# Late query blocks of the first tile: loaded in the middle of the second tile's mixer, and one more in layer three

### Which function is being tuned?

```python
def peer_ffn(xn, w_query, sub_keys, expert_u, expert_v):
    q = (xt @ w_query).reshape(T, PEER_HEADS, 2, QUERY_HALF)
    s = jnp.einsum('thpd,hpnd->thpn', q, sub_keys).astype(jnp.float32)
    s_top, i_top = lax.top_k(s, PEER_TOPK)
    cand = s_top[:, :, 0, :, None] + s_top[:, :, 1, None, :]
    cand_idx = i_top[:, :, 0, :, None] * N_KEYS + i_top[:, :, 1, None, :]
    g_s, sel = lax.top_k(cand, PEER_TOPK)
    idx = jnp.take_along_axis(cand_idx, sel, axis=-1)
    g = jax.nn.softmax(g_s, axis=-1)
    u = jnp.take(expert_u, ic, axis=0)
    a = jnp.einsum('td,thkd->thk', xc, u)
    w = gc * jax.nn.gelu(a, approximate=False)
    v = jnp.take(expert_v, ic, axis=0)
    return jnp.einsum('thk,thkd->td', w, v)
```

### What does the change do?

In layer two q2 and q3, and in layer three also q3, are loaded once into kept places (q2 after the mixer's c0, q3 after u0; in layer three q3 after the mixer's q). They stay there for both tiles. The first tile's product with such a block is put into the second tile's mixer: after the gates of the convolution, and in layer three after the rotary step. The second tile's own product with it comes after its norm, with its other queries. Each product has its own load of keys, where two steps of layer two shared one before.

```diff
 def queries(s):
-    late = SHARED[layer(s)]
-    both = [(b, (s - 1, s)) for b in late] if tile(s) else []
-    return both + [(b, (s,)) for b in range(4) if b not in late]
+    return [b for b in range(4) if tile(s) or b not in LATE[layer(s)]]
...
+    def late(n):
+
+        for b in LATE[layer(s)][n:n + 1] * tile(s):
+            put("ACT", "take", f"q{b}", US["take"], asked(s - 1, b), step=s - 1)
+            picked(s - 1, b)
+            best(s - 1, b)
...
-        x = out_products(put("DVE", "gates", "b", US["gates"], conv, product("b1", first)))
+        f = put("DVE", "gates", "b", US["gates"], conv, product("b1", first))
+        late(0)
+        late(1)
+        x = out_products(f)
     else:
...
         rope = put("DVE", "rope", "moba", US["rope2"], kept)
+        late(0)
         turned("moba_q", rope)
...
-SHARED = [(), (2, 3), ()]
-KEPT = [[(0, "out0"), (1, "c0")],
-        [(0, "out1"), (1, "u0"), (2, "q")],
+LATE = [(), (2, 3), (3,)]
+LOAD_LATE = {(3, "u1"): 2, (3, "b0"): 3, (5, "lat"): 3}
+KEPT = [[(0, "out0"), (1, "c0"), (1, "q2")],
+        [(0, "out1"), (1, "u0"), (1, "q3"), (2, "q"), (2, "q3")],
         [(0, "q0"), (1, "c1"), (2, "k")],
...
     for s in range(STEPS):
...
             if name[0] != "q" or len(name) != 2:
                 block(s, name)
+            if (s, name) in LOAD_LATE:
+                b = LOAD_LATE[s, name]
+                block(s, f"q{b}")
+                out.append(("keys", s - 1, str(b), 0))
...
-        for b, _ in queries(s):
-            block(s, f"q{b}")
+        for b in queries(s):
+            if b not in LATE[layer(s)]:
+                block(s, f"q{b}")
             out.append(("keys", s, str(b), 0))
```

More of the change, by code:

```diff
@@ L254, in window, with asked, picked, best @@
         return out_products(turned("win_o1", end), begun=2)
+    def asked(step, b):
+        return products([(step, f"q{b}")], (step, "copy", "ffn1", 0))[0]
+    def picked(step, b):
+        put("PE", "key", f"key{b}", US["key"], (step, "take", f"q{b}", 0), step=step)
+    def best(step, b):
+        names = halved_top(step, b)
+        for name in names:
+            top = (step, "key", f"key{b}", 0)
+            for kind in ("topA", "topB", "topC"):
+                for j, us in enumerate(US[kind]):
+                    exp = [(step, "gate_exp", name, 0)] if (kind, j) == ("topC", 3) else []
+                    us = us / 2 + 0.1 if len(names) > 1 else us
+                    top = put("DVE", kind, name, us, top, *exp, part=j, step=step)
+                    if (kind, j) == ("topB", 2):
+                        put("ACT", "gate_exp", name, US["gate"] / len(names), top, table="exp", step=step)
+    def late(n):
[3 more added lines that the diff above has]
+            best(s - 1, b)
     first = normed("mix", (s - 2, "X", "", 0) if s >= TILES else ("x", s))
@@ L297, in dense @@
         put("PE", "gain", "final", US["gain"], last)
[L299 to L317, removed]
+    for i, b in enumerate(queries(s)):
         if s == 0 and i > 0:
-            picked(*todo[i - 1])
-        made = products([(step, f"q{b}") for step in steps], *[(step, "copy", "ffn1", 0) for step in steps])
+            picked(s, b - 1)
+        made = asked(s, b)
         if i == 1 and s == 0:
-            best(*todo[0])
-        for step, mm in zip(steps, made):
-            put("ACT", "take", f"q{b}", US["take"], mm, step=step)
+            best(s, b - 1)
+        put("ACT", "take", f"q{b}", US["take"], made)
         if i > 0 and s > 0:
-            picked(*todo[i - 1])
+            picked(s, b - 1)
         if i > 1 or i == 1 and s > 0:
-            best(*todo[i - 1])
-    picked(*todo[-1])
-    best(*todo[-1])
+            best(s, b - 1)
+    picked(s, queries(s)[-1])
+    best(s, queries(s)[-1])
     if s == 1:
-        put("DVE", "angles", "", US["angles"], (s, "topC", "3", 3), (s, "topC", "1", 3))
+        put("DVE", "angles", "", US["angles"], (s, "topC", "3", 3))
         put("ACT", "angles", "", 0.8, (s, "angles", "", 0), table="sin")
@@ L380, in loaded_for @@
 def loaded_for(s, name):
-    if kept_place(layer(s), name):
-        return TILES * layer(s)
-    if name in [f"q{b}" for b in SHARED[layer(s)]]:
+    if name in [f"q{b}" for b in LATE[layer(s)]]:
         return TILES * layer(s) + 1
-    return s
+    return TILES * layer(s) if kept_place(layer(s), name) else s
 def last_use(s, name, j):
@@ L426 @@
 KEYS = [(s, int(b)) for what, s, b, _ in LOADS if what == "keys"]
[L427 to L438, removed]
 def before_load(what, s, name, j):
@@ L586, in kept_apart @@
         if kind == "take" and name[0] == "q" and len(name) == 2:
-            m = KEY_USES.index((s, int(name[1])))
+            m = KEYS.index((s, int(name[1])))
             if m >= 2:
-                return done.get((KEY_USES[m - 2][0], "key", f"key{KEY_USES[m - 2][1]}", 0))
+                return done.get((KEYS[m - 2][0], "key", f"key{KEYS[m - 2][1]}", 0))
         return 0.0
@@ L614, in ready @@
             if kind == "key":
-                m = keys_of(s, int(name[3:]))
+                m = KEYS.index((s, int(name[3:])))
                 if ("keys", m) not in loaded:
@@ L629, in load_ready @@
             m = KEYS.index((s, int(name)))
-            return done.get((keys_last(m - 2)[0], "key", keys_last(m - 2)[1], 0)) if m >= 2 else 0.0
+            return done.get((KEYS[m - 2][0], "key", f"key{KEYS[m - 2][1]}", 0)) if m >= 2 else 0.0
         return 0.0
@@ L1056, in _ @@
                     if m >= 2:
-                        sp.wait_ge(sc_done.sem, sc_done.count(*keys_last(m - 2)))
+                        sp.wait_ge(sc_done.sem, sc_done.count(KEYS[m - 2][0], f"key{KEYS[m - 2][1]}"))
                     sp.dma_start(kbuf[:, m % 2, :], keys[layer(s), int(name)]).then_inc(k_in[m % 2], 16)
@@ L1282, in sub_keys @@
                 b = int(name[3:])
-                u, m = KEY_USES.index((s, b)), keys_of(s, b)
+                m = KEYS.index((s, b))
                 sc_free(s, name)
@@ L1288, in sub_keys @@
                     mm = nc.tensor.matmul(sc_bank(s, name)[:, j * P:(j + 1) * P],
-                                          queryT[:, u % 2, j * P:(j + 1) * P],
+                                          queryT[:, m % 2, j * P:(j + 1) * P],
                                           kbuf[:, m % 2, j * P:(j + 1) * P], start=True, stop=True)
@@ L1344, in take @@
                 if name[0] == "q" and len(name) == 2:
-                    u = KEY_USES.index((s, int(name[1])))
+                    u = KEYS.index((s, int(name[1])))
                     if u >= 2:
-                        act.wait_ge(sc_done.sem, sc_done.count(KEY_USES[u - 2][0], f"key{KEY_USES[u - 2][1]}"))
+                        act.wait_ge(sc_done.sem, sc_done.count(KEYS[u - 2][0], f"key{KEYS[u - 2][1]}"))
                     dst = queryT[:, u % 2, :]
```

### Where does the old version spend its time?

One profiled execution on the slowest core, in us unless ns is written; L12 is line 12 of the kernel. 1 busy time (PEld: TensorE's weight loads), 2 busy tenths in 40 slices (PEclk: granted clock), 3 DMA queues, 4 the chain that ended last, 5 costly groups with the idle time before them and its releaser, 6 DMA issues.

```text
span 2345.4 us, 21032 instructions
## 1 busy us (share of the span) xinstructions
PE 1862.2 (79%) x6238; PEld 949.1 (40%) x6238; DVE 1667.1 (71%) x3572; ACT 934.9 (40%) x2670; POOL 907.6 (39%) x772
## 2 busy tenths in 40 slices
PE   8988878777977678977777778887877788787786
PEld 5544344522743236643323333632333355322222
DVE  3388777878857777677777756778875767774445
ACT  3244673335223332233443552335364523543333
POOL 0143445335523453332345423244543433444342
PEclk8999999999999889998999889899989989999999
DMA  7199999999999999989999999999999999999997
GB/s 307 75 421 420 421 421 421 421 421 410 422 421 420 420 409 420 420 345 422 421 422 421 421 419 421 420 419 406 419 414 422 411 420 420 420 419 422 421 421 300
DMA packets 134247, 945.01 MB, mean 403 GB/s; under 512 B 15678, under 2 KB 15862, under 8 KB 20726
## 3 DMA queue, kind: packets, MB, share of 16 engines
q0 software_dynamic: 110592, 805.36, 82.9%
q1 hardware_dynamic: 23542, 138.33, 14.3%
HBM read 942.57 MB, written 1.05 MB: 402 GB/s over the span
## 4 chain that ended last, share of the span: by engine, by line
DMA 61%; PE 19%; DVE 7%; ACT 7%; issue 4%; POOL 2%; DVEq 0%; SPq 0%; ACTq 0%; POOLq 0%
DMA ring<-in_uv,idx 57%; PE y L1304 11%; DVE ring L1708 4%; PE acc L1183 3%; DMA wbuf<-in_wts 3%; PE acc L1176 2%; POOL ring L1082 2%; ACT diag L1480 1%; DVE x L1699 1%; ACT wgt L1470 1%; ACT L1467 1%; ACT ge L1467 1%; PE tp L1232 1%; ACT L1449 1%; PE acc L1274 1%
## 5 line engine op out<-in xcount | busy, mean ns | idle before, releaser
L1304 PE MATMUL y<-ring,diag 128*128 128x512 f32 x2268 | 1177.3, 652 | 399.9 <-ACT diag L1480 382.9
L1082 POOL DMA_INDIRECT ring<-in_uv,idx x768 | 907.4, 1181 | 1412.4 <-PE y L1304 953.6
L1708 DVE CUSTOM_DVE_ANT_0 ring<-ring,h 128x1024 f32<-128x1024 f32 x768 | 938.2, 1223 | 471.9 <-DMA ring<-in_uv,idx 469.1
L1304 PEld LDWEIGHTS y<-ring,diag 128*128 128x128 f32 x2268 | 416.7, 201 | 1057.6 <-ACT diag L1480 701.6
L1467 ACT ACTIVATE ge<-a 128x1 f32<-128x1 f32 x768 | 155.1, 202 | 1180.1 <-DVE a L1708 1178.8
L1699 DVE SCALAR_TENSOR_TENSOR x<-ring,wgt,x 128x1024 f32<-128x1024 f32 x201 | 257.9, 1283 | 103.1 <-ACT wgt L1470 101.6
L1470 ACT ACTIVATE wgt<-ge,gate 128x1 f32<-128x1 f32 x768 | 226.1, 294 | 25.0
L1480 ACT ACTIVATE diag<-id_s,wgt 128x128 f32<-128x128 f32 x567 | 227.6, 401 | 18.6
L1176 PEld LDWEIGHTS acc<-fT,wbuf 128*128 128x128 f32 x1792 | 210.8, 194 | 34.8 <-issue 29.5
L1176 PE MATMUL acc<-fT,wbuf 128*128 128x128 f32 x1792 | 213.3, 278 | 12.7 <-DMA wbuf<-in_wts 9.0
L1183 PE MATMUL acc<-wbuf,fT 128*128 128x512 f32 (+1 forms) x320 | 142.3, 593 | 18.3 <-DMA wbuf<-in_wts 15.9
(11 more groups left out here) (165 smaller groups left out, 1184.3 us busy)
## 6 DMA issues: line engine op xcount, KB each, us to landing
wbuf<-in_wts SPq DMA_DIRECT2D x96, 1024.0 KB, 11.2
wkeep<-in_wts SPq DMA_DIRECT2D x12, 1024.0 KB, 24.0
ring<-in_uv,idx POOLq DMA_INDIRECT x768, 15.3
ring<-in_wts SPq DMA_DIRECT2D x6, 1024.0 KB, 11.4
kbuf<-in_keys SPq DMA_DIRECT2D x22, 256.0 KB, 12.3
caches<-in_wts SPq DMA_DIRECT2D x4, 1024.0 KB, 17.4
wbuf<-in_wts SPq DMA_DIRECT2D x4, 832.0 KB, 8.8
wbuf<-in_wts SPq DMA_DIRECT2D x2, 768.0 KB, 8.4
```

Of the source, the lines that this page charges most:

```text
L1082: nc.gpsimd.indirect_dma_start(ring[:, n % RING, :], None, uv[layer(s)], bass.IndirectOffsetOnAxis(ap=idx[:, tile(s), k:k + 1], axis=0),). ...
L1304: mm = nc.tensor.matmul(y[half][:], diag[:, (d - 1) % DIAGS, :], ring[:, n % RING, D + half * BLK:D + (half + 1) * BLK], start=(k == y_end ...
L1708: ins = v.tensor_tensor_reduce(u, u, h[:, tile(s), :], 1.0, 0.0, ALU.mult, ALU.add, a[:, c:c + 1])
```

### How fast was the old version?

| | |
|---|---|
| median of 3 runs | 2345.69 us (2345.44 to 2346.8) |
| profiled execution | 2347.42 us, span 2345.4 us |
| DMA | 945.01 MB, mean 403 GB/s |
| software (gather) queue | 110592 packets, 805.36 MB |
| hardware (load) queue | 23542 packets, 138.33 MB |
| PE, DVE, ACT, POOL busy | 79%, 71%, 40%, 39% of the span |
| chain that ended last | DMA 61%, of it the gathers 57%; PE 19% |
| loads of keys | 22 of 256 KB |
| loads of half blocks to the stream buffers | 104, to kept places 22 |

### Faster or slower?

Change in run time: -0.37%.

| | before | after |
|---|---|---|
| median | 2347.60 us (8 runs, 2345.44 to 2348.22) | 2338.03 us (8 runs, 2337.22 to 2339.97) |
| ratio to before | 1 | 0.9963 (95%: 0.9953 to 0.9972), 8.7 us (6.6 to 11.0) |
| span of the profiled execution | 2345.4 us | 2335.4 us |
| DMA | 945.01 MB | 943.43 MB |
| loads: half blocks to stream buffers, to kept places, keys | 104, 22, 22 | 96, 28, 24 |

The kernel became 0.37% faster. The time before, 2345.69 us in the three runs that the prediction had, is 2347.60 us over all eight.

A forecast was written before the change was run, and what follows sets the result against it. The prediction took the 16 DMA engines at 421 GB/s as the bound: 2345.7 less 3.7 (bytes) and 9.5 (late heads' stall) gives 2332.5, plus 1 for new dips, so 2333.5 us, range 2328.5 to 2340.5.

The forecast's parts named there:

- The bound: From about 1100 us to near the end, 16 DMA engines move 420 to 422 GB/s; time is bytes over rate plus idleness.
- The wait of the late heads: Layer two, middle step: gathers wait 15.85 us for an index, 10.5 us of transfer lost; all but about 1 us regained.
- The step that failed: Layer two: asking q2, q3 after the gates (936.4), not the ffn norm (960.0), brings the index at about 990 to 1000.
- The bytes: Layer three loads q3 once, 2.10 MB less; two more key loads, 0.52 MB; net 1.57 MB, 3.7 us at 421 GB/s.
- The new dips: Some new DMA dips from the reordered work, 1 us added to the forecast time.
- work moved between the engines counts only if it delays an index: Work moved between PE, ACT and DVE costs time only if it delays an index that the gathers wait for.
- Layer three's slack: Layer three, step 5's first index: slack some 33 us; pushed by 50 us, 17 us DMA idleness, about 2350 us; slower 0.05.
- Faster: The whole kernel becomes faster: chance 0.87, against 0.08 for within 0.2% and 0.05 for slower.

### Why was the prediction right on the time, and wrong on what took the wait away?

**The bound.** The prediction took the kernel as bound by the 16 DMA engines at 421 GB/s, with time saved only by fewer bytes or by less idleness of these engines. That held where it could be tested: the changed kernel moves 411 to 422 GB/s in nearly every slice between its first gathers and its end, and 2.10 MB more cost 4.7 to 5.2 us, where 421 GB/s makes 5.0.

**The wait of the late heads.** The main cause of the gain is that this wait went; the second is 1.58 MB less to load. Before, the gathers of the first tile's heads 4 to 7 in layer two stood still for 15.85 us because their indices were not chosen, and 10.5 us of transfer were lost in 1030 to 1050 us. In the changed kernel the index comes at 983.76 us instead of 1040.47, and nothing is lost there. With the two tiles' products put back in pairs after the norm, at the same bytes, the kernel took 2345.38 us against 2338.03 (6.9 to 7.4 us more, by which of its two sets of runs it is compared with), and 13.1 us of transfer were lost between 900 and 1050 us. The size was predicted well. The index was expected at 990 to 1000 us, and there two errors made up for each other: from the gates, 20 us were set down for streaming in blocks and 30 us for the choice; measured, the product waited for no block and began 0.2 us after the gates, and 45 us passed from the first scores to the index. That the index came out near the forecast was in part luck.

**The step that failed.** The prediction said the wait goes because the products are asked for right after the gates and not after the second tile's ffn norm. That is not needed. With each tile's product made by itself, but after the norm and with the blocks loaded where the old list had them, the kernel took 2339.13 us, no gather waited for the late heads' index, and the index came 48 us after the norm. With pairs it came 79 us after it. What delayed the first tile's index was work that nobody was waiting for: before the first scores with q2 TensorE made four block products, for both tiles with q2 and with q3 (scores at 999.34 us before), where the kernel with single products made one (977.07 us). That accounts for 22 of the 31 us by which the index came earlier; the other 9 us lie in the choice on VectorE and stay open. The place right after the gates has the index 25 us earlier still (983.76 against 1009.19 us), and no time clear of the noise came of it (2338.03 and 2338.52 us in its two sets of runs, against 2339.13).

**The bytes.** 1.57 MB less, 3.7 us, was predicted from one block of 2.10 MB and two loads of keys. Measured were 1.58 MB (945.01 to 943.43). With layer three's part taken out the kernel took 2343.22 us, 4.7 to 5.2 us more than the changed one, where 2.10 MB at 421 GB/s are 5.0 us.

**The new dips.** 1 us of wait left over and 1 us of dips were set down. Measured, nothing of the wait was left, and the dips and the rest came to 4.2 us (10.5 + 3.7 expected at most, 10.0 of span gained). This is the mis-sized term. 3.6 us of it is one hole at the boundary of steps 1 and 2, near 850 us, in a stretch that the change does not touch in any line. The order there comes out of a model that plans all steps together: the second gathered row of step 2 was added up on VectorE before, with its weight made ahead of the norm's square root, and is added up on TensorE after, with its weight behind the root. The hole goes with the place of the late products in the plan: with them in the mixer, and at most the transposes moved by hand, 4.8 to 5.5 us of transfer were lost in 750 to 900 us in each of four profiled executions; with them after the norm, the kernel before among these, 1.9 to 2.7 us in each of three.

The prediction had also said that work moved between the engines counts only if it delays an index. That step failed here: the gather at 852.11 us waited 5.70 us for TensorE to free a place in the ring buffer, and for no index. With the row's dot product and weight put ahead of the root and the transposes behind its sum, the hole shrank (1.3 us lost in 850 to 860 us against 3.1), but the time stayed (2338.42 against 2338.52 us beside it). Which small dips a kernel has at its step boundaries, and where their time goes when one is mended, is open; executions of one kernel differ by as much.

**Layer three's slack.** The prediction feared that the extra choice ahead of the second tile's attention would push the first index of step 5 by 50 us, against a slack of 33 us, for a total of 2350 us. It was pushed by 25.7 us (1967.89 to 1993.54), and since the gathers were ready for it some 11 us earlier than before, one gather waited 4.75 us, about 1 us of transfer. With layer three's part left out, no gather waited for that index. The danger was real and its size smaller.

**The time.** 2333.5 us was predicted with 2328.5 to 2340.5, and 2338.03 was measured. Of the 4.5 us between, about 2 are the time of the kernel before, from which it counted (2345.69 us in three runs, 2347.60 in eight), and the rest is the new dips. "Faster" was right: 8.7 us by the ratio, against 12.2.

### What carries over to other kernels?

When a transfer queue bounds a kernel, book the span as bytes over its undisturbed rate plus the lost transfer of each stretch. The sum closes by construction and proves nothing, but the table by stretches shows at once where a change gained transfer and where it lost some: here 10.8 us gained at one place and 3.6 lost at another, 200 us away. When two consumers share a loaded block, finish the one that somebody waits for before the other is begun: sharing the load needs the block to stay, not the work to be paired. When an index arrives when it was forecast, check the terms one by one, for two of them can be wrong in opposite directions. An order planned over the whole program moves work in places that the change does not touch, so look at the stretches there before explaining a shortfall by the change itself.

### What did the runs show of the hardware?

A switch of ScalarE's function table cost 1.28 us, and the next instruction followed 0.01 us after it (load from 844.37, the root at 845.66). The Trainium skill, page "ScalarE: Activation LUTs", section "What ACT_TABLE_LOAD costs", has about 1283 ns for the load, which agrees, and about 1380 ns of drain on top, which this trace does not show beside it: from the start of the norm's square to the first instruction of the next row's weight, with two switches between, 4.07 us passed (843.20 to 847.27). By the page's figures the two switches alone would be an estimated 5.3 us; the measurement decides.

A pause between gathers is not always idle DMA. In the changed kernel no gather was issued between these two (the timeline of the gathers), and DMA moved 423 GB/s in 1030 to 1040 us all the same:

```profile
1025.75 0.94 POOL L1080 DMA_INDIRECT ring<-in_uv,idx  x1 [0.47 <-PE y L1302]
1032.84 0.94 POOL L1080 DMA_INDIRECT ring<-in_uv,idx  x1 [6.14 <-issue]
```

Weight loads and gathers already issued were on the engines; what held the second gather back the profile does not say. The wait of a queue is to be priced by what the DMA engines moved meanwhile, not by its length: between 900 and 1050 us the kernel before waited 15.85 us and lost 10.8 us of transfer, and the one with the products in pairs waited 25.63 us and lost 13.1.
